# Two more half units of weight stream ahead of a layer's narrow products

## The edit

In `layer_order` four half units of the stream, in place of two, come ahead of the narrow products. Two still stand between them and the first step of the gated linear attention, which is the low-rank product. Of that lane and the block attention behind it, each step comes two half units later up to the last few, and the lanes of rope and mLSTM keep their places. The number of half units, and all work, is the same. At the end of the list the last steps of the block attention stand one entry later among the branch products, and three of the latter, in place of four, stand between `turn2` and the first `branch2`.

```diff
--- before.py
+++ after.py
@@ -373,7 +373,7 @@
              [(("moba",), 6)] * 12 + [(("turn2",), 6)],
              [(("rope",), c) for c in rope],
              [(("mlstm",), c) for c in mlstm] + [(("turn1",), 9)]]
-    stream(2)
+    stream(4)
     order.append("narrow")
     stream(2)
     while any(lanes):
```

## The computation

```python
def hybrid_layer(x, ...):
    hn = rms_norm(x, norm1_g)
    proj = hn @ w_in
    (g_q, g_k, g_v, g_g, g_a, m_q, m_k, m_v,
     l_q, l_k, l_v, l_o, l_i, l_f, br_gate) = jnp.split(proj, offsets, axis=-1)
    log_a = jax.nn.log_sigmoid((g_a @ gla_a_up + gla_a_b)) / GLA_GATE_NORM
    ...
```

## Where the time went without the edit

| what | before |
|---|---|
| time, median of 3 (lowest, highest) | 1488.62 us (1487.71, 1488.68) |
| the profiled execution's own time | 1485.22 us |
| its span | 1483.3 us |
| TensorE busy | 1431.9 us, 97% |
| VectorE busy | 977.0 us, 66% |
| ScalarE busy | 719.8 us, 49% |
| chain that ended last | TensorE 81%, VectorE 7%, ScalarE 5% |
| TensorE in 13.9 to 19.4 us, the first two half units | busy 5.50 of 5.50 us, granted clock 1.00 |
| granted clock over the span | 0.996 |

### One profiled run, no edit

One profiled execution on the slowest core, in us unless ns is written; L12 is line 12 of the kernel. 1 busy time (PEld: TensorE's weight loads), 2 busy tenths in 40 slices (PEclk: granted clock), 3 DMA queues, 4 the chain that ended last, 5 costly groups with the idle time before them and its releaser, 6 DMA issues.

```text
span 1483.3 us, 19227 instructions
## 1 busy us (share of the span) xinstructions
PE 1431.9 (97%) x7140; PEld 1106.6 (75%) x7140; DVE 977.0 (66%) x1366; ACT 719.8 (49%) x980; POOL 148.9 (10%) x139
## 2 busy tenths in 40 slices
PE   7999999999999999999999999999999989999997
PEld 6787777888888788777788787878778876555543
DVE  4788767768677778976777788877655773321114
ACT  4645477354444554457654544444466443333221
POOL 0355000000000016600000000000000010000000
PEclk9999999999999999999999999999999999999999
DMA  7444443467767645443445767664432329999992
GB/s 301 165 147 170 142 137 119 142 222 265 296 240 293 229 151 179 142 151 134 142 142 181 290 239 276 247 258 167 153 118 96 114 101 382 421 421 421 420 422 91
DMA packets 45725, 323.69 MB, mean 218 GB/s; under 512 B 5441, under 2 KB 5697, under 8 KB 7233
## 3 DMA queue, kind: packets, MB, share of 16 engines
q1 hardware_dynamic: 38160, 277.89, 49.5%
q0 software_dynamic: 4608, 33.56, 5.9%
q10 hardware_dynamic: 2866, 11.02, 2.1%
HBM read 321.40 MB, written 1.05 MB: 217 GB/s over the span
## 4 chain that ended last, share of the span: by engine, by line
PE 81%; DVE 7%; ACT 5%; issue 3%; DMA 3%; ACTq 0%; POOL 0%; DVEq 0%; SPq 0%
PE PS L261 77%; PE PS L266 4%; DMA stage<-wexp 2%; ACT S L281 2%; DVE PR L299 1%; DVE w_lo L288 1%; ACT L281 1%; ACT w_hi L281 1%; DVE S L288 1%; DVE a_lo L299 1%; ACT a_hi L281 1%; DMA stage<-wall 1%; DVE S L299 1%; DVE fix L288 0%; DMA X<-x_in 0%
## 5 line engine op out<-in xcount | busy, mean ns | idle before, releaser
L281 ACT ACTIVATE w_hi<-stage 128x1024 fp32r<-128x1024 f32 x364 | 382.7, 1057 | 471.0 <-PE PS L261 455.3
L288 DVE TENSOR_TENSOR w_lo<-stage,w_hi 128x1024 fp32r<-128x1024 f32 x364 | 452.6, 1255 | 223.8 <-ACT w_hi L281 223.4
L261 PE MATMUL PS<-w_hi,a_hi 128*128 128x512 f32 x1024 | 411.7, 402 | 12.8 <-DVE w_lo L288 5.7
L261 PE MATMUL PS<-w_hi,a_lo 128*128 128x512 f32 x1024 | 399.8, 390 | 0.0
L261 PE MATMUL PS<-w_lo,a_hi 128*128 128x512 f32 x1024 | 399.7, 390 | 0.0
L261 PEld LDWEIGHTS PS<-w_hi,a_hi 128*128 128x128 f32 x1024 | 192.3, 188 | 63.3 <-issue 11.9
L261 PEld LDWEIGHTS PS<-w_hi,a_lo 128*128 128x128 f32 x1024 | 192.2, 188 | 41.5
L261 PEld LDWEIGHTS PS<-w_lo,a_hi 128*128 128x128 f32 x1024 | 192.6, 188 | 37.8 <-issue 1.0
L329 POOL TENSOR_TENSOR st<-st,mhalf 128x8 f32<-128x8 f32 (+3 forms) x28 | 30.6, 1094 | 874.3 <-DVE st L295 874.0
L261 PE MATMUL PS<-w_hi,h_hi 128*128 128x512 f32 (+1 forms) x224 | 90.0, 402 | 2.4 <-issue 2.4
L261 PE MATMUL PS<-stage,pack 128*32 128x512 f32 (+2 forms) x448 | 87.3, 596 | 0.0
(11 more groups left out here) (273 smaller groups left out, 1808.9 us busy)
## 6 DMA issues: line engine op xcount, KB each, us to landing
stage<-wall SPq DMA_DIRECT2D x169, 1024.0 KB, 4.9
stage<-wexp SPq DMA_DIRECT2D x96, 1024.0 KB, 14.4
PR<-wada POOLq DMA_DIRECT2D x32, 1024.0 KB, 9.5
G<-gate_b ACTq DMA_DIRECT2D x2, 1536.0 KB, 8.2
lsm<-small ACTq DMA_DIRECT2D x2, 563.0 KB, 3.5
X<-x_in ACTq DMA_DIRECT2D x1, 1024.0 KB, 6.1
stage<-wall ACTq DMA_DIRECT2D x2, 512.0 KB, 7.3
PR<-rows ACTq DMA_DIRECT2D x1, 1024.0 KB, 5.4
```

The source lines that it names most:

```text
L261: ins = self.e.matmul(out, lhsT, rhs, start=start, stop=stop, skip_group_check=True)
L281: self.tell(self.e.activation(out, in_, func, **kw), sem, chain)
L288: self.tell(self.e.tensor_tensor(out, a, b, op), sem, chain)
```

## A guess before measuring

TensorE, busy 97% of the span, was taken to bound the kernel. Waiting of 4.5 and 1.2 us plus 2.5 of half clock made 8.2 us: 1488.6 - 8.2 = 1480.4, predicted as 1480.5 us, range 1478.5 to 1483.5.

## Measured

Change in run time: -0.8%.

The kernel after takes 1477.74 us (median of 4 runs, 1475.07 to 1478.74), the kernel before 1488.65 us beside it: 10.9 us less, ratio 0.992 with a 95% interval from 0.9905 to 0.9936. In a second set of 5 runs it took 1475.77 us against 1488.65 (0.9911, 0.9896 to 0.9926).

The account below looks back on a forecast made before the run.

Parts of the forecast that it names:

- Fill the 4.5 us gap with work that is ready: Layer 0, ahead of the narrow products: half units 2 and 3, already split, fill TensorE's wait; 4.50 us go.
- The idle time costs again by the clock, 2.5 us: Layer 0's narrow products: granted clock 0.52 no longer falls, so they take 3.3 us in place of 5.8.
- 1.2 us in layer 1: Layer 1, ahead of the narrow products: TensorE's wait of 1.24 us goes.
- The two half units behind the narrow products keep VectorE's scaling hidden: Between narrow products and low-rank product: two half units stay, so VectorE's scaling remains hidden; no size given.
- The later lanes only cost, up to 3 us: Gated linear attention two half units later beside busy VectorE, and one filler fewer behind the softmax's end: up to 3 us lost.
- The way to a slower kernel, lanes that hold TensorE back: Both layers: realigned lanes delay weight splits and second turn, 6 us each, 12 in all, giving 1492 us; chance of slower 0.03.

## Afterwards

### Why the prediction was right on the gap and wrong on the lanes

The main cause of the measured gain is the gap in layer 0: TensorE stood idle for 4.5 us ahead of the narrow products and then ran them at a granted clock of 0.52, and with two half units put into the gap both are gone. The gap fell to zero, and the products went from 5.8 to 3.3 us at a clock of 1.00: 7.0 of the 10.1 us between the two profiled spans. The second cause, which was not forecast, is the later gated linear attention: its long steps on ScalarE no longer hold up the evacuations, in which ScalarE copies a finished chunk's sums out of the bank that TensorE wants next. That alone measured 2.1 us.

- **Fill the 4.5 us gap with work that is ready: right.** Both half units were split in time; TensorE ran without a stop from the first half unit to the narrow products, and came to them 0.9 us after their weights were ready.
- **The idle time costs again by the clock, 2.5 us: right, and shown by itself.** With 17 matmuls of ones in the gap and nothing else changed, the narrow products took 3.3 us and the kernel was 3.1 us faster (1.3 to 4.2). The clock has two levels here. The products of 256 columns followed each other every 0.213 us behind the gap (17 steps from 25.29 to 28.92 us, granted clock 0.50 from 24 to 29) and every 0.117 us in layer 1 (granted clock 1.00), the levels of 1.2 and 2.4 GHz. "TensorE: Matmul & The Clock Gate" in the Trainium skill, Part 1, gives these as the idle and the busy level. Its section "Wait — 56ns, not 53.3ns?" gives the time from start to start as the columns divided by 1.2 GHz at the lower level, and by 2.4 GHz plus about 2.5 ns at the upper. For 256 columns that is, as an estimate from that page, 213 and 109 ns; the trace agrees on the first, and for the second it has 117, where the measurement decides.
- **1.2 us in layer 1: right.** That wait is gone too, and there the clock had not fallen, so nothing more was to be had.
- **The two half units behind the narrow products keep VectorE's scaling hidden: right.** No wait stands at the low-rank product after.
- **The later lanes only cost, up to 3 us: wrong, and this is the step that failed.** A lane is the row of steps of one mixer in the list. The prediction booked the later gated linear attention as a risk in a stretch where VectorE is nearly full, and nothing as a gain. VectorE did become fuller there (56.75 of 60 us), and TensorE idled less. With the lanes alone moved by two half units the kernel took 1486.5 us against 1488.65, 2.1 us less (0.7 to 4.0). That, with the 8.2 us forecast (4.5 and 1.2 us of waiting and 2.5 of half clock), makes 10.3, near the 10.9 us measured.

Why the lanes gain can be read in the timeline of the kernel before, ScalarE from 44 to 51 us and TensorE's first matmul of the next chunk:
```profile
44.35 1.28 ACT L281 ACT_TABLE_LOAD   x1
45.64 1.06 ACT L281 ACTIVATE S<-S 128x1024 f32<-128x1024 f32 x1
46.72 1.28 ACT L281 ACT_TABLE_LOAD   x1
48.01 1.06 ACT L281 ACTIVATE S<-S 128x1024 f32<-128x1024 f32 x1
48.98 1.04 ACT L281 ACTIVATE w_hi<-stage 128x1024 fp32r<-128x1024 f32 x1
49.92 0.67 ACT L281 ACTIVATE PR<-PS,st 128x512 f32<-128x512 f32 x1
...
50.65 0.50 PE L261 MATMUL PS<-w_hi,a_hi 128*128 128x512 f32 x1 [0.62 <-ACT PR L281]
```
The gate's exponential and logarithm, each with a table load ahead, hold ScalarE for 4.6 us. Right behind them a chunk ends, and TensorE waits for its evacuation. A chunk is four half units long. Two half units later the pair falls into the middle of a chunk, as in the kernel after, its timeline of ScalarE:
```profile
42.30 1.28 ACT L281 ACT_TABLE_LOAD   x1
43.60 1.06 ACT L281 ACTIVATE S<-S 128x1024 f32<-128x1024 f32 x1
44.68 1.28 ACT L281 ACT_TABLE_LOAD   x1
45.97 1.06 ACT L281 ACTIVATE S<-S 128x1024 f32<-128x1024 f32 x1
46.94 1.99 ACT L281 ACTIVATE w_hi<-stage 128x1024 fp32r<-128x1024 f32 x2
49.45 1.06 ACT L281 ACTIVATE w_hi<-stage 128x1024 fp32r<-128x1024 f32 x1 [0.52 <-PE PS L261]
50.75 0.69 ACT L281 ACTIVATE PR<-PS,st 128x512 f32<-128x512 f32 x1 [0.24 <-PE PS L261]
```
Now ScalarE waits for TensorE at the evacuation, and not the other way round. "ScalarE: Activation LUTs" in the Trainium skill, section "What ACT_TABLE_LOAD costs", gives 1283 ns for a load, and the 1.28 us of these rows agree; the further 1380 ns of draining that it adds to a switch do not show here, where the load starts 0.02 us after the work ahead of it. That it is the place within the chunk, and not lateness, is borne out by the kernel with the gap filled and the lanes four half units later: there the wait of 0.62 us is back behind the same two loads. The next step of the lane, its exponentials, does the same 12 us later in the kernel before:
```profile
59.51 2.16 ACT L281 ACTIVATE S<-S 128x1024 f32<-128x1024 f32 x2
...
62.52 0.67 ACT L281 ACTIVATE PR<-PS,st 128x512 f32<-128x512 f32 x1
...
63.24 0.50 PE L261 MATMUL PS<-w_hi,a_hi 128*128 128x512 f32 x1 [0.94 <-ACT PR L281]
```
In layer 1 only this step makes TensorE wait, for 0.43 us. With the lanes moved by two half units, alone or in the change, all three waits are gone.

- **The way to a slower kernel, lanes that hold TensorE back: it did not happen here, but it is real.** With four half units in place of two between the narrow products and the low-rank product, and the gap filled all the same, the kernel took 1488.75 us, 13.0 above the change and no better than the one before. About 8.5 us of that are waits of TensorE that the change does not have, most of them for evacuations and for VectorE's part of the gated linear attention; some 2.5 us are in no wait, and their cause is open.

What stays open: the two sets give 10.9 and 12.9 us, the waits and the clock behind the gap account for 10.6 (8.2, and 2.4 of the lanes), and the executions of one kernel lie 3 to 7 us apart. Their granted clock goes with them: of 27 runs of the kernel before the slowest (1491.76 us) had 0.990 and the fastest (1485.27 us) 0.996. The traces show one place where it is lost, in the last block, which the change leaves alone. From 1100 to 1110 us the granted clock was 1.00 in the profiled execution of the kernel before and in the first one of the kernel after, 0.83 with 17 matmuls of ones in the gap, and 0.66 with 28 of them, with the lanes alone moved, and with the lanes moved by four half units. Read at the same matmuls of the stream, these three left the stretch 3.2 to 3.3 us later, against the kernel before, than they had entered it. The profiled executions of the kernels before and after, 1485.22 and 1475.07 us, are near the fast ends of their runs. Why the clock falls in some executions and not in others was not tried.

### What to carry to other kernels

An idle stretch of TensorE costs twice where the granted clock falls in it: price the wait, then look at the clock of the work behind it, and fill the gap with ready work that has to be done anyway. In a fixed interleaving, moving one entry moves whole lanes against the rhythm of the stream: compare where the long steps of the evacuating engine fall within a chunk before and after, since a shift by half a chunk gained 2.1 us here, and one by a whole chunk, with the same gap filled, gave the entire gain back. A busier engine in the next stretch is no sign of a cost by itself; look for which wait ends last.

### What the runs showed of the hardware

- The clock fell before the gap had ended, and stayed down over work without a gap: after TensorE stopped at 19.7 us it was granted at 0.50 from 23 to 29 us, though TensorE was busy again from 24.19. With the lanes alone moved, where the gap is 5.12 us, it was 0.50 from 22 to 28 us. Part of the low clock fell on idle time, so the narrow products paid 2.5 us for it.
- The clock also fell with TensorE busy throughout: 0.83 from 625 to 635 us in the kernel after, where 12 products of 4x4 and four f32 transposes stand between half units. In the kernel before and in a second profile of the kernel after the same work kept 1.00.
- A matmul of f32 ones, 128x128 by 128 columns, is issued as two and took 0.229 us a pair.
